# Gate tiles as three products on high and low parts, with a ring of four weight slots ahead of the experts

### Which function is being tuned?

```python
def gla_mixer(x, S0, w_in, w_a2, b_a, g_norm, w_out):
    q, k, v, r, a_lr = jnp.split(x @ w_in, [QK_W, 2 * QK_W, 2 * QK_W + V_W, 2 * QK_W + 2 * V_W], axis=-1)
    ...
    o, S_T = gla_recurrence(q, k, v, log_a.reshape(b, t, GLA_HEADS, GLA_DK), S0.astype(F32))
    o = rms_norm(o, g_norm).reshape(b, t, V_W).astype(x.dtype)
    y = (jax.nn.silu(r) * o) @ w_out
    return y, S_T.astype(S0.dtype)

def mlstm_mixer(x, C0, n0, m0, w_in, b_gate, g_norm, w_out):
    q, k, v, o_pre, g_pre = jnp.split(x @ w_in, [QK_W, 2 * QK_W, 2 * QK_W + V_W, 2 * QK_W + 2 * V_W], axis=-1)
    ...
    h = rms_norm(h, g_norm).reshape(b, t, V_W).astype(x.dtype)
    y = (jax.nn.sigmoid(o_pre) * h) @ w_out

def trunk(x, ...):
    for i in range(DEPTH):
        h = rms_norm(x, norm_mix[i])
        x = x + mixer(h)                 # gla_mixer, then mlstm_mixer
        h = rms_norm(x, norm_ffn[i])
        x = x + channel_mixer(h)         # swiglu, then moe_swiglu
    return rms_norm(x, norm_final), ...
```

### Which lines change?

- The gate tiles run as three products on high and low parts. New splits: `gate_bits` (ScalarE, high part of a weight piece), `gate_lo` (VectorE, low part), `normed_hi` and `normed_lo` (the same for the normalised input; the low part is written over `hT`). The parts take up three places of the ring.
- Until the experts the ring has four slots (`EARLY_RING`); the expert loop still has seven, in the order `LATE_ORDER`, and its first seven loads wait for `late_free`.
- For the norms of the FFN and of layer 1, GpSimd adds the eight squared pieces one by one (`add_squares`), and TensorE has one product with ones (`norm_of_sum`); for the head norm of the GLA layer GpSimd adds pairs, and TensorE has four products for eight.
- In layer 1, `scores(1)` comes ahead of part of `norm_steps` and `r_tile(1)`, `decay(2)` and `scores(2)` come behind `update(0)`, and the reading of `L1den` with its reciprocal comes behind the loop over the sample memories.
- Filling matmuls: 14 become 11 at the start, 9 become 11 ahead of `Mrank`, and two come behind it.

```diff
 RING = 7
+EARLY_RING = 4
+LATE_ORDER = (6, 4, 5, 2, 3, 0, 1)
...
-                use(l + f"sc{tt}", 3)
+                use(l + f"sc{tt}", (3, 7, 3)[tt])
...
         def slot(i):
-            s = i % RING
+            s = i % EARLY_RING
             return ring[:, s * SLOT:(s + 1) * SLOT], s
         def expert_slot(j):
-            return slot(N_STATIC + j)
+            s = LATE_ORDER[j % RING]
+            return ring[:, s * SLOT:(s + 1) * SLOT], s
...
+        late_free = [full("L1r5"), full("L1r7"), full("L1r7"), full("L1w1"), full("L1w3"), full("L1w5"), full("L1w7")]
...
+        GATE_AT = (N_QKV, N_MIX + N_FFN + N_QKV)
+        h_spots = [ring_lo[:, 5 * SLOT + kt * T:5 * SLOT + (kt + 1) * T] for kt in range(KT - 1)]
+        th_hi = [*h_spots, area(23168, T, of=work_split)]
+        th_lo = [hT_split[:, kt * T:(kt + 1) * T] for kt in range(KT)]
+        gate_hi = [ring_lo[:, s * SLOT:(s + 1) * SLOT] for s in (6, 4)]
+        def gate_parts(l, n):
+            raw, s = slot(GATE_AT[l] + n)
+            return raw, gate_hi[n % 2], ring_lo[:, s * SLOT:(s + 1) * SLOT]
...
-                if i >= RING:
-                    sp.wait_ge(*static_loads[i - RING][1])
+                if i >= EARLY_RING:
+                    sp.wait_ge(*static_loads[i - EARLY_RING][1])
...
-                    sp.wait_ge(*static_loads[N_STATIC + j - RING][1])
+                    sp.wait_ge(*late_free[j])
...
+            for h in range(GH):
+                gp.wait_ge(osq_ready, h + 1)
+                gp.tensor_tensor(sq0[:, 2 * h, :], sq0[:, 2 * h, :], sq0[:, 2 * h + 1, :], ALU.add).then_inc(osq_added, 1)
+            def add_squares(i):
+                for kt in range(1, KT):
+                    gp.wait_ge(sq_ready, KT * i + kt + 1)
+                    n = (KT - 1) * (i - 1) + kt
+                    gp.tensor_tensor(hT[:, 0, :], hT[:, 0, :], hT[:, kt, :], ALU.add).then_inc(sq_added, 1)
+                    gp.wait_ge(sq_added, n)
+            add_squares(1)
             gp.wait_ge(S_stored, S_DONE)
             gp.wait_ge(prompt_S_stored, 16)
+            add_squares(2)
...
-            for n in range(14):
+            for n in range(11):
                 pe.matmul(bk[:, 0:P], ones[:, :], ident[:, :], start=True, stop=True)
...
+            def norm_of_sum(i, name):
+                bk = begin(name)
+                pe.wait_ge(sq_added, (KT - 1) * i)
+                end(pe.matmul(bk[:, 0:T], ones[:, :], hT[:, 0, :], start=True, stop=True), name)
+                normed[0] = i // 2
...
             def r_tile(l, m):
+                g = int(l[1])
+                if m == 0:
+                    pe.wait_ge(tlo_ready, KT * (g + 1))
                 if m % 2 == 0:
-                    r_weights[0] = weights().rearrange("p (k n) -> p k n", k=KT)
+                    taken[0] += 1
+                    pe.wait_ge(gatelo_ready, 4 * g + m // 2 + 1)
+                    r_weights[0] = [w.rearrange("p (k n) -> p k n", k=KT) for w in gate_parts(g, m // 2)[1:]]
+                hi, lo = r_weights[0]
                 name = f"{l}r{m}"
                 bk = begin(name)
-                end(rows_of(bk, r_weights[0], hT, m % 2 * P, KT, P), name)
+                o = slice(m % 2 * P, (m % 2 + 1) * P)
+                for kt in range(KT):
+                    mm = three(bk[:, 0:T], hi[:, kt, o], lo[:, kt, o], th_hi[kt], th_lo[kt], kt == 0, kt == KT - 1)
+                end(mm, name)
...
             bk = begin("L0ns")
-            for g in range(8):
-                pe.wait_ge(osq_ready, g // 2 + 1)
-                mm = pe.matmul(bk[0:MH, 0:T], head_col[:, g // 2, :], sq0[:, g, :], start=(g == 0), stop=(g == 7))
+            for h in range(GH):
+                pe.wait_ge(osq_added, h + 1)
+                mm = pe.matmul(bk[0:MH, 0:T], head_col[:, h, :], sq0[:, 2 * h, :], start=(h == 0), stop=(h == GH - 1))
...
-                            norm(1, "Fss")
+                            norm_of_sum(1, "Fss")
...
-            norm(2, "L1ss")
+            norm_of_sum(2, "L1ss")
...
             begin("L1nu")
-            norm_steps((0, 1))
-            r_tile("L1", 1)
+            norm_steps((0,))
             scores(1, "0", 0, 4)
             scores(1, "1", 4, 4)
+            norm_steps((1,))
+            r_tile("L1", 1)
             end(norm_steps((2, 3)), "L1nu")
-            decay(2, "", 0, MH)
-            scores(2, "", 0, MH)
...
             update("L1", 0)
+            decay(2, "", 0, MH)
+            scores(2, "", 0, MH)
             r_tile("L1", 2)
...
-            for n in range(9):
+            for n in range(11):
                 pe.matmul(bk[:, 0:T], ones[:, :], going[:, :], start=True, stop=True)
...
             end(mm, "Mrank")
+            for n in range(2):
+                pe.matmul(psum[uses["Mga1"][0]][:, 0:T], ones[:, :], going[:, :], start=True, stop=True)
...
+            def gate_bits(l, n):
+                raw, hi, _ = gate_parts(l, n)
+                i = GATE_AT[l] + n
+                ac.wait_ge(slot_loaded[i % EARLY_RING], 16 * (i // EARLY_RING + 1))
+                if n >= 2:
+                    ac.wait_ge(*full(f"L{l}r{2 * n - 3}"))
+                ac.activation(hi, raw, ACT.Copy).then_inc(gatehi_ready, 1)
+            def normed_hi(l, kts):
+                for kt in kts:
+                    ac.wait_ge(h_ready, KT * l + kt + 1)
+                    ac.activation(th_hi[kt], hT[:, kt, :], ACT.Copy).then_inc(thi_ready, 1)
...
-            values("L0")
+            def prepare_gates(s, tt):
+                if tt == 1 and s in (1, 2):
+                    normed_hi(0, range(4 * s - 4, 4 * s))
+                if tt == 2 and s in (1, 2):
+                    gate_bits(0, s - 1)
+            values("L0", prepare_gates)
...
             gate("L0", 1, ACT.Silu)
+            gate_bits(0, 2)
...
             gate("L0", 3, ACT.Silu)
+            gate_bits(0, 3)
             output("L0", o0, 1)
...
+            def beside_values(s, tt):
+                if tt == 1 and s in (0, 1):
+                    normed_hi(1, range(4 * s, 4 * s + 4))
+                if (s, tt) in ((1, 2), (2, 1)):
+                    gate_bits(1, s - 1)
+                if (s, tt) == (3, 0):
+                    decay_exp(0)
+            values("L1", beside_values)
...
             gate("L1", 1, ACT.Sigmoid)
+            gate_bits(1, 2)
             decay_exp(2)
...
             gate("L1", 3, ACT.Sigmoid)
+            gate_bits(1, 3)
             output("L1", num, 1)
...
+            def gate_lo(l, n):
+                raw, hi, lo = gate_parts(l, n)
+                ve.wait_ge(gatehi_ready, 4 * l + n + 1)
+                ve.tensor_tensor(lo, raw, hi.bitcast(F32), ALU.subtract).then_inc(gatelo_ready, 1)
+            def normed_lo(l, kts):
+                ve.wait_ge(*full(("L0lr", "L1g")[l]))
+                for kt in kts:
+                    ve.wait_ge(thi_ready, KT * l + kt + 1)
+                    ve.tensor_tensor(th_lo[kt], hT[:, kt, :], th_hi[kt].bitcast(F32), ALU.subtract).then_inc(tlo_ready, 1)
...
-            values_lo("L0", 0)
+            values_lo("L0", 0, (0, 1))
+            normed_lo(0, range(0, 4))
+            values_lo("L0", 0, (2,))
+            gate_lo(0, 0)
+            normed_lo(0, range(4, KT))
+            gate_lo(0, 1)
+            values_lo("L0", 0, (3,))
...
+                if c in (1, 3):
+                    gate_lo(0, 2 + c // 2)
...
             decay_rows(0)
+            normed_lo(1, range(0, KT))
+            gate_lo(1, 0)
...
             decay_scores(1)
+            gate_lo(1, 1)
...
+                if c == 0:
+                    gate_lo(1, 2)
                 if c == 1:
                     sample_queries()
...
+            gate_lo(1, 3)
             for b in range(NB):
                 ve.wait_ge(C_scaled, b + 1)
                 for half, x in enumerate("ab"):
                     free(add_memory(Cs[b], take(f"L1us{b}{x}"), half), f"L1us{b}{x}")
-                if b == 2:
-                    free_step(ve.tensor_copy(rows[:, 8, :], take("L1den")[0:MH, 0:T]), "L1den")
-                    step(stt(rows[:, 9, :], rows[:, 8, :], -1.0, rows[:, 8, :], ALU.mult, ALU.max))
-                    step(ve.tensor_tensor(rows[:, 9, :], rows[:, 9, :], rows[:, 6, :], ALU.max))
-                    step(ve.reciprocal(rows[:, 9, :], rows[:, 9, :]))
+            free_step(ve.tensor_copy(rows[:, 8, :], take("L1den")[0:MH, 0:T]), "L1den")
+            step(stt(rows[:, 9, :], rows[:, 8, :], -1.0, rows[:, 8, :], ALU.mult, ALU.max))
+            step(ve.tensor_tensor(rows[:, 9, :], rows[:, 9, :], rows[:, 6, :], ALU.max))
+            step(ve.reciprocal(rows[:, 9, :], rows[:, 9, :]))
```

More of the change, by code:

```diff
@@ L414, in trunk_kernel @@
         sq_ready = sem("sq_ready")
+        sq_added = sem("sq_added")
+        osq_added = sem("osq_added")
         inv_ready = sem("inv_ready")
@@ L443, in trunk_kernel @@
         gated_ready = sem("gated_ready")
+        thi_ready = sem("thi_ready")
+        tlo_ready = sem("tlo_ready")
```

(16 more changed lines are left out.)

### What did one profiled run look like?

The page is one execution under the profiler, slowest core; times in us unless marked ns, Lnnn a source line. Parts: engine busy times, 40 slices in busy tenths (PEclk is TensorE's granted clock), DMA queues, the critical chain, the costliest instruction groups (busy, mean ns, idle before and its releaser), DMA issues.

```text
span 1616.8 us, 23231 instructions
## 1 busy us (share of the span) xinstructions
PE 1594.8 (99%) x8704; PEld 1248.6 (77%) x8704; DVE 1213.9 (75%) x1192; ACT 1003.2 (62%) x871; POOL 126.3 (8%) x173
## 2 busy tenths in 40 slices
PE   9999999999999899999999999999999999999997
PEld 7986999999998778677677677677677767777775
DVE  5634766654745565888888888888888988988888
ACT  5514543424432446777777777777778778778776
POOL 2011000000102223000000000000000000000010
PEclk9999999999998899999999999999999999999999
DMA  8545444445433355999999999999999999999993
GB/s 238 161 141 175 157 150 164 163 157 177 152 104 104 79 101 181 380 378 367 381 372 365 382 369 362 385 373 360 387 372 356 391 374 352 392 375 352 392 369 147
DMA packets 234521, 450.00 MB, mean 278 GB/s; under 512 B 16988, under 2 KB 83600, under 8 KB 234464
## 3 DMA queue, kind: packets, MB, share of 16 engines
q1 hardware_dynamic: 226208, 422.98, 73.0%
q0 software_dynamic: 7632, 24.54, 5.5%
q10 hardware_dynamic: 624, 1.70, 0.3%
HBM read 434.62 MB, written 14.57 MB: 278 GB/s over the span
## 4 chain that ended last, share of the span: by engine, by line
PE 97%; DVE 1%; ACT 1%; issue 0%; POOL 0%; DVEq 0%; POOLq 0%
PE bank L975 27%; PE bank L977 27%; PE bank L976 27%; PE bank L969 4%; PE bank L1571 1%; PE bank L1162 1%; PE bank L1230 1%; PE bank L960 1%; PE bank L1198 1%; PE bank L1185 1%; PE bank L1174 1%; PE bank L1505 0%; PE bank L1153 0%; PE bank L934 0%; PE bank L1455 0%
## 5 line engine op out<-in xcount | busy, mean ns | idle before, releaser
L2609 DVE TENSOR_TENSOR w_lo<-ring,w_hi 128x2048 fp32r<-128x2048 f32 x337 | 770.9, 2290 | 122.0 <-ACT w_hi L1935 120.0
L1935 ACT ACTIVATE w_hi<-ring 128x2048 fp32r<-128x2048 f32 x337 | 645.4, 1918 | 224.6 <-PE bank L977 224.5
L975 PE MATMUL bank<-w_hi,xg_hi 128*96 128x512 f32 x896 | 355.6, 397 | 0.9 <-DVE xg_lo L2619 0.9
L977 PE MATMUL bank<-w_hi,xg_lo 128*96 128x512 f32 x896 | 353.9, 395 | 0.0
L976 PE MATMUL bank<-w_lo,xg_hi 128*96 128x512 f32 x896 | 351.6, 392 | 0.0
L975 PE MATMUL bank<-work_split 128*128 128x288 f32 (+2 forms) x968 | 284.6, 294 | 0.0
L977 PE MATMUL bank<-work_split,ring_lo 128*128 128x288 f32 x776 | 228.4, 294 | 0.0
L976 PE MATMUL bank<-work_split 128*128 128x288 f32 x776 | 228.4, 294 | 0.0
L977 PEld LDWEIGHTS bank<-w_hi,xg_lo 128*96 128x96 f32 x896 | 144.4, 161 | 62.9
L975 PEld LDWEIGHTS bank<-w_hi,xg_hi 128*96 128x96 f32 x896 | 144.5, 161 | 61.4 <-DVE w_lo L2609 2.3
L976 PEld LDWEIGHTS bank<-w_lo,xg_hi 128*96 128x96 f32 x896 | 145.0, 162 | 60.0
(11 more groups left out here) (429 smaller groups left out, 1757.0 us busy)
## 6 DMA issues: line engine op xcount, KB each, us to landing
ring<-in_moe_w_gu_dram SPq DMA_DIRECT2D x225, 1024.0 KB, 6.1
ring<-in_moe_w_down_dram SPq DMA_DIRECT2D x112, 1024.0 KB, 6.0
ring<-in_ffn_w_gu_dram SPq DMA_DIRECT2D x22, 1024.0 KB, 5.1
ring<-in_gla_w_in_dram SPq DMA_DIRECT2D x12, 1024.0 KB, 9.1
ring<-in_mlstm_w_in_dram SPq DMA_DIRECT2D x12, 1024.0 KB, 5.2
ring<-in_ffn_w_down_dram SPq DMA_DIRECT2D x8, 1024.0 KB, 4.8
out_dram<-work POOLq DMA_DIRECT2D x9, 512.0 KB, 3.3
ring<-in_gla_w_out_dram SPq DMA_DIRECT2D x4, 1024.0 KB, 4.8
```

What stands on the lines that cost most here:

```text
L975: pe.matmul(out, w_hi_, x_hi, start=first, stop=False, skip_group_check=True)
L977: return pe.matmul(out, w_lo_, x_hi, start=False, stop=last, skip_group_check=True)
L1935: ac.activation(w_hi[:, j % SPLIT, :], src, ACT.Copy).then_inc(whi_ready, 1)
L2609: ve.tensor_tensor(w_lo[:, j % SPLIT, :], src, w_hi[:, j % SPLIT, :].bitcast(F32), ALU.subtract)\
```

### How long did it take before?

| | us |
|---|---|
| median of 3 runs | 1617.48 (1615.91 to 1618.01) |
| time of the profiled execution | 1618.63 |
| span of the profiled execution | 1616.8 |
| TensorE (PE) busy | 1594.8 (99%) |
| VectorE (DVE) busy | 1213.9 (75%) |
| ScalarE (ACT) busy | 1003.2 (62%) |
| GpSimd (POOL) busy | 126.3 (8%) |

### Did it help?

The edit saved 1.3% of the run time.

| | before | after |
|---|---|---|
| median, us | 1616.7 (4 runs, 1615.88 to 1618.01) | 1597.85 (4 runs, 1588.18 to 1598.31) |
| ratio | | 0.9868, 95% interval 0.983 to 0.9907 |
| time of the profiled execution, us | 1618.63 | 1597.65 |
| span of the profiled execution, us | 1616.8 | 1595.1 |
| granted clock, mean of that execution | 0.988 | 0.989 |

The change took 18.9 us off by medians. In the two profiled executions all of it lies ahead of the experts: their first product starts 21.75 us earlier, and the span is 21.7 us shorter.

The account below looks back on a forecast made before the run. TensorE was taken to bound the kernel up to the experts; 30 us gross saving less 10.5 given back made 19.5 net, so 1598 us was predicted, range 1588 to 1608, with 0.91 for faster by over 0.2%.

Parts of the forecast that it names:

- TensorE's stream sets the time up to the experts: Up to the experts, TensorE's gapless instructions bound the kernel; shortening them shortens the end unless a wait opens instead.
- 18 us from the gate tiles: Both mixers: sixteen gate tiles, about 70 us as plain fp32, would take 52 as products on parts, 18 us less.
- the price of a product, 0.12 us: Gate tiles: 24 products on parts at 0.12 us each would take 2.88 us, against 3.88 for a plain tile.
- the three slow tiles: Gate tiles at a fallen clock, 5.77, 6.69 and 5.77 us, were scaled by 2.88/3.88 like the others.
- fillers give their saving back to a wait: r tiles that fill waits: about 3.5 us of saving lost in the mLSTM layer, 1.5 in the GLA layer.
- The new splits: On VectorE and ScalarE: mostly in idle time, but some ahead of scores and sample keys, costing 2.5 us.
- The sums: Two norm sums cut from 16 passes to 2 save 7 us together; the halved GLA head sum saves 2.
- GpSimd's adds: The serial adds on GpSimd that replace summing passes would give back 1 us.
- The reciprocal chain: Taken out of the sample-memory loop, where TensorE waits for its 1.95 us and three short steps, it saves about 3.
- The ring of four: First FFN weights are asked for only as the out-projection's tiles end, and ScalarE and VectorE block on them: 2 us lost.
- a wait at each FFN load: Four slots leave TensorE waiting about 1 us at each of 34 FFN loads: 34 us lost, 1632 us; slower 0.06.

### Why the time was right and several terms were not

The kernel went from 1616.7 to 1597.85 us, and 1598 was forecast. It is faster because TensorE's stream ahead of the experts is shorter, and three parts of the change carry nearly all of it: with the gate tiles as plain fp32, the squares summed on TensorE and the reciprocal chain inside the sample loop put back together, the kernel took 1612.45 us. That is 14.3 us more than the new one by medians, and 16.6 when both are brought to the same mean granted clock by the 1.21 us per 0.001 that the runs of one kernel show ("at equal clock" below). The largest is the gate tiles: with these alone put back it took 1604.39 us, 6.2 us more by medians and 8.7 at equal clock. At equal clock the sums are worth 4.7 and the reciprocal chain 2.7. That TensorE's stream sets the time up to the experts, and that shortening it shortens the end, held.

- The prediction had 18 us from the gate tiles. The step that failed is the price of a product, 0.12 us. That row came from a value tile with 256 columns, as the timeline of the kernel before shows:

```profile
84.30 0.28 PE L976 MATMUL bank<-ring_lo,work_split 128*96 128x256 f32 x1
84.41 0.28 PE L977 MATMUL bank<-work_split 128*96 128x256 f32 x1
...
172.36 0.29 PE L975 MATMUL bank<-work_split 128*128 128x288 f32 x1
172.49 0.29 PE L976 MATMUL bank<-work_split 128*128 128x288 f32 x1
172.62 0.29 PE L977 MATMUL bank<-work_split,ring_lo 128*128 128x288 f32 x1
```

  A gate product has 288 columns and steps at 0.13. A tile takes 3.19 us for 3.88, so sixteen tiles at the full clock give 11, not 18. The Trainium skill, page "TensorE: Matmul & The Clock Gate", section "Wait — 56ns, not 53.3ns?", has back-to-back products start N / 2.4 GHz + about 2.5 ns apart; an estimate by that is 122.5 ns for 288 columns and 109 for 256. The steps here are 131 to 133 ns and 118, so the measurement decides; in proportion to the columns the two agree.
- Scaling the three slow tiles by the same factor, from 18.2 us to 13.5, missed too. In the profiled execution they took 14.8 (4.90, 5.03 and 4.91), and r6 of the mLSTM layer, 4.08 before, now ran at the lower clock as well, in 4.91. Which tiles are met differs from execution to execution: r6 took 3.38 us in the kernel with the reciprocal chain put back alone, and r4 of the GLA layer 3.37 in the one with the sums put back.
- That fillers give their saving back to a wait, 3.5 us in the mLSTM layer and 1.5 in the GLA layer, held for one tile of the six behind the head sums. Behind the mLSTM head sum the norm rows came 3.98 us later in place of 4.08, though r5 is shorter: TensorE now waits 0.6 us for VectorE's head norm. In the GLA layer r5 to r7 keep what they save, 12.66 us from the head sum to the out-projection for 14.75 (157.18 to 171.93 before):

```profile
149.97 0.33 PE bank L1010
...
162.63 0.33 PE bank L1010
```

  In the mLSTM layer r6 and r7 wait for nothing. From the first norm rows to the out-projection it was 12.83 us for 12.61, because r6 ran at the lower clock; with the reciprocal chain put back alone r6 ran at the full clock, and the stretch took 11.29. Nor is it lost behind that: from the out-projection to the experts it is 47.93 us for 49.56. So about 0.6 us stands against the 5 put down; the lower clock of r6, which two of the four profiled kernels with gate tiles on parts show, is not in the prediction.
- The new splits were given 2.5 us, where they stand ahead of scores and sample keys. The place was right. The size is about 1 us: against the kernel with plain gate tiles, TensorE waits 0.4 and 0.2 us more at the scores of the two layers and 0.4 more for a sample key.
- The sums were given 9 us less 1 for GpSimd's adds. With them put back on TensorE the kernel took 1600.42 us, 4.7 more at equal clock. The passes were priced nearly right (3.16 us saved at each norm and 1.94 at the head sum, 8.3 together); what comes back is more than 1 us. The adds took 0.92 to 0.96 us each, one behind the other, and TensorE waits for them at both norms: 0.4 us at the FFN's and 1.2 at layer 1's, where it waits 0.8 more for VectorE soon after. None of these waits is in the trace with the sums on TensorE. Together they are 2.4 us, and the prediction had none at layer 1. VectorE's two-input operations on 128 x 288 took 0.45 to 0.47 in the kernel before. The Trainium skill, page "GPSIMD Engine Reference", section "3.1 Elementwise — side-by-side cycle accounting", has a two-input fp32 add of 2048 elements at about twice VectorE's time; these traces agree on 288.
- The reciprocal chain was given 3 us. In its stage, from the first sample key to the mLSTM head sum, it holds 3.2 to 4.7 (29.67 us with it inside, 25.02 to 26.50 in executions without), in the whole time about 2.7 at equal clock, too little to show in plain times (1597.14 with it inside).
- The ring of four was given 2 us, at the FFN's first weights. Alone it cost 1.3 (ratio 1.0013, interval 1.0001 to 1.0024), and the place was right. The way to a slower kernel, a wait at each FFN load, did not come: a load lands in about 5 us, and TensorE is busy all the time from 200 to 400 us.
- Nothing was put down for the rest of the change: the fills, the orders and the move of the second score tile to PSUM bank 7. They bring some 2.5 us, by difference only. With two fills behind `Mrank` the gather runs 5.57 us for 7.21. TensorE's wait of 1.4 us for VectorE at the scores of the GLA layer is gone even with the three parts put back; the bank is the likely reason, which was not tried alone. The input transposes start 1.4 us earlier behind 11 filling matmuls for 14, but the first norm sum only 0.8, and in the repeat of the new kernel later than before (19.82 us for 18.26), so no gain is shown at the start. The gather's rows, before and after:

```profile
631.78 7.21 PE bank L1505 x48
```

```profile
610.59 1.07 PE bank L1536 x4
611.67 5.57 PE bank L1545 x48
```

So the time was met because errors cancelled, which is luck. Inside the gate tiles a gross saving 7 us too high stood against losses to fillers and splits some 6 us too high: 10.5 us net was forecast, and 8.7 measured at equal clock. The sums were put at 8 net for 4.7, the ring at 2 for 1.0 to 1.3, and the 2.5 us of what was left out filled most of the gap.

### What carries over to other kernels?

Price a product from a row of its own width: a step read off a narrower tile next to it turned a saving of 0.7 us a tile into 1.0. A tile that fills a wait is worth only what the wait leaves of it, so ask for each one what ends last behind it: here that was another engine for one tile of the six behind the head sums, and TensorE itself for the others. Where work moves to a slower engine in steps that follow one another, look for its last step at every place that waits for it, not at one. Where the clock moves between runs, compare stages of the traces, or runs at equal granted clock, before a plain time is taken to say that a part does nothing.

### What was not expected of the hardware?

The granted clock moved the time of one and the same kernel by 14 us, 1588.18 us at a mean of 0.996 and 1602.08 at 0.987, and about 1.2 us went with each 0.001. The trace shows it as products that step at 0.24 for 0.133 us behind stretches of narrow products or of waits. Which tiles are met differs from run to run: between 480 and 500 us the granted clock was 0.74 in one execution and 0.91 in another of nearly the same kernel. What decides it in a given run was not tried.
